# Ten matmuls over ones before x lands, and x turned block by block instead of tile by tile

## The chip, the cores and the metric

The kernel runs on one core of a Trainium2 chip. The metric is the time of one execution on the device in microseconds (us). TensorE, VectorE, ScalarE, GpSimd and SyncE each follow their own list of instructions and wait for each other through semaphores; DMA queues move data between HBM and SBUF.

## The reference

One inference step of one decoder layer over 288 tokens: 256 of a prompt and 8 x 4 of samples with stored state, d_model 1024. Everything is float32.

```python
hn = rmsnorm(x, g_mix)
z = hn @ w_in                                  # 1024 x 5120: xa | u_glu (2 parts) | gate_a | gate_b
y_a, h_last = rglru(causal_dwconv(xa), h0, ...)        # width 4
v = u_glu[..., :D_CONF] * sigmoid(u_glu[..., D_CONF:])
y_b = silu(layernorm(causal_dwconv(v))) @ w_conf_pw + b_conf_pw     # width 31
m = sigmoid(gate_a) * y_a + sigmoid(gate_b) * y_b
h = x + m @ w_out
y = rmsnorm(h + moe(rmsnorm(h, g_ffn), ...), g_final)  # top 4 of 32 experts, clamped SwiGLU
```

where `rmsnorm(x, g) = x * rsqrt(mean(x * x) + eps) * g`. The new convolution and recurrence states are outputs too.

## The kernel before, in words

The tokens lie in three tiles of `acc` [128, 3, 1024]: tiles 0 and 1 are the prompt (128 rows each), tile 2 holds the 32 sample tokens, and its other 96 rows are cleared by VectorE. SyncE loads tiles 0 and 1 (L467), ScalarE's queue g_mix and tile 2 (L745, L746). Behind x, SyncE's queue loads w_in in 1 MB halves of a ring of six slots (L491, L493); the first columns come in two parts, for the upper and the lower rows of w_in.

The projections want x with the channels on the partitions. TensorE therefore turns x against the identity `ident`: channel block k (of NT = 8) of tile i is turned by `turn` (L1072) into PSUM bank k at the columns of tile i. `hn0` to `hn6` fill the banks 0 to 6, `hn7` waits until bank 0 has been emptied. The loops are in L1076 to L1089: for the tiles 2, 0, 1 (TILE_ORDER), each as it lands, the blocks 0 to 6; then block 7 over the three tiles. The turn of tile 1 tells `filled` that a block is complete, since tile 1 comes last.

The norm's factor is not applied before the projection of the first value tile (`va0`, `vb0`). VectorE takes each turned block out of PSUM times g_mix as `hraw` (`take_raw`, L1736). Beside that ScalarE sums the squares of each token (`square`, L756, tile order 2, 0, 1) and takes roots (`root`, L761); VectorE makes the mean (`mean_square`, L1719), the inverse (L1725) and puts it on a diagonal (`factor`, L1741). TensorE spreads the three diagonals over the partitions (`spread_factors`, L1096) between the fourth and the fifth block of `va0`, and VectorE scales `va0`, `vb0` and the eight blocks `hn` with the result. All later projections (`w_in_job`, L1113) read `hn`.

The order on VectorE in this place is written out by hand: the means of tile 2 and 0, the diagonal of tile 2, block 0, the diagonal of tile 0, block 1, the mean of tile 1, block 2, the diagonal of tile 1, blocks 3 to 7. GpSimd builds the constants at the start: four memsets (`ident`, `tri`, `ones`, `ones_h`), two selects, an iota and two additions; TensorE waits for all of them (`s_const` 6) ahead of the first turn, ScalarE for `ones` ahead of a first square root, which loads its table.

After the turns the projections, the two convolutions (VectorE), the recurrence, w_out and the router follow, then the 32 experts. Ring slots for later weights are loaded as TensorE tells that it has used them (`filled` up to w_out, `used` among the experts). PSUM bank 7 (`ps[:, BANKS, :]`) holds the spread factors and later the convolution's sums.

Of the kernel before, what the change touches and what calls it, by code (L numbers as in the profile page):

```python
# [26 lines left out]
P = 128  # L27
D = 1024
NT = D // P
# [3 lines left out]
T = T_P + T_S  # L33
TILES = 3
# [18 lines left out]

EARLY = 8
AHEAD = 5
TILE_ORDER = (2, 0, 1)


BK_GU, BK_D, BK_X, BK_SEL, BK_HT, BK_OUT = 0, 2, 3, 4, 5, 6
BANKS = 7  # L60
# [33 lines left out]
JOB = {name: j for j, (name, _) in enumerate(JOBS)}  # L94
# [7 lines left out]
def build(nc, A, O):  # L102
    with ExitStack() as ctx:
# [8 lines left out]
        acc = sb("acc", [P, TILES, D])  # L112
# [17 lines left out]
        ones_h = sb("ones_h", [P, P], BF16)  # L130
# [36 lines left out]
        hn = by_tile(hn_w)  # L167
# [72 lines left out]
        ps = ctx.enter_context(nc.psum_tensor("ps", [P, 8, 512], F32))  # L240

        def bank(j):
            return ps[:, BK_D if j == JOB["rank"] else j % BANKS, :]
# [27 lines left out]
        filled = sem("psum_filled")  # L271
# [3 lines left out]
        s_const = sem("constants_ready")  # L275
# [125 lines left out]
        def gu_chunk(e, q):  # L401

            return 6 * e - 3 + q - later(e, EARLY + 1) - (type(e) is not int or e > AHEAD + 1)

        def d_chunk(e, q):

            past = type(e) is not int or e > AHEAD or (e, q) == (AHEAD, 1)
            return 6 * e + 7 + q - later(e, EARLY) - past - (4 if type(e) is int and e == E - 1 else 0)
# [53 lines left out]
        with nc.Block() as block:  # L462

            @block.sync
            def _(sp):
# [93 lines left out]
                sp.dma_start(first_down_rows[1], w_down[0, 1, :, 3 * D:4 * D]).then_inc(s_fdr, 16)  # L559
                sp.dma_start(ahead[:, 2 * D:3 * D], w_down[AHEAD, 0, :, 2 * D:3 * D]).then_inc(s_ahead, 16)  # L560
                sp.wait_ge(filled, JOB["logits2"] + 1)
                sp.dma_start(ahead_rows[3], w_down[AHEAD, 0, :, 3 * D:4 * D]).then_inc(s_ahead, 16)
                load_gu(1, 1)
# [4 lines left out]
                for h in range(2):  # L568
                    sp.wait_ge(*((filled, JOB["out11"] + 1) if h else (s_oh, 1)))
                    sp.dma_start(ring[:, slot, h * HALF:(h + 1) * HALF],  # L570
                                 w_up[1, 0, :, h * HALF:(h + 1) * HALF]).then_inc(landed[slot], 16)
                sp.dma_start(ahead[:, 0:2 * D], w_down[AHEAD, 0, :, 0:2 * D]).then_inc(s_ahead, 16)

# [41 lines left out]
            @block.gpsimd  # L615
            def _(pool):

                pool.memset(ident[:], 0.0).then_inc(s_seed, 1)
                pool.memset(tri[:], 1.0).then_inc(s_seed, 1)
                pool.memset(ones[:], 1.0 / D).then_inc(s_const, 1)  # L620
                pool.memset(ones_h[:], 1.0).then_inc(s_const, 1)
                pool.wait_ge(s_seed, 1)
                pool.affine_select(out=ident[:], in_=ident[:], compare_op=ALU.not_equal, fill=1.0, base=0,
                                   pattern=[[-1, P]], channel_multiplier=1).then_inc(s_const, 1)
# [39 lines left out]
                for c in range(0, NT, 2):  # L664
# [14 lines left out]
                    for cc in (c, c + 1):  # L679
# [3 lines left out]
                        for t in range(STEPS):  # L683
                            ins = pool.tensor_tensor(taps_s[:, cc % 2, :, t, :], v[:, :, t:t + KC], w, ALU.mult)
# [59 lines left out]
            def _(act):  # L744
                act.dma_start(g_mix[:], A["g_mix"][0].rearrange("(p k) -> p k", k=NT)).then_inc(s_gain, 16)  # L745
                act.dma_start(acc[0:T_S, 2, :], flat(A["x_sample"])).then_inc(s_x[2], 16)  # L746
                act.wait_ge(s_const, 1)
                act.activation(stat[:, 8 * TILES - 1:], ones[:, 0:1], ACT.Sqrt)
                def empty(name):

# [30 lines left out]
                for c in range(NT):  # L781
                    if c:
                        z = empty(f"va{c}")
# [6 lines left out]
                        z = empty(f"vb{c}")  # L790
# [6 lines left out]
                    if c == 1:  # L797
                        z = empty("sta")[:, 0:NT * 32].rearrange("p (c r) -> p c r", c=NT)
# [3 lines left out]
                        for i in range(4):  # L802
                            z = empty(f"stc{i}")
                            for h in range(2):
                                dst = vx[:, 2 * i + h, HC + T_P:].rearrange("p (s t) -> p s t", s=SEQS)[:, :, 0:HC]
                                ins = act.copy(dst, z[:, h * SEQS * HC:(h + 1) * SEQS * HC].rearrange("p (s t) -> p s t", s=SEQS))
                            ins.then_inc(empt_a, 1)

                for c in range(NT):
                    z = empty(f"xa{c}")  # L810
# [120 lines left out]

                for n, i in enumerate(TILE_ORDER):
                    act.wait_ge(s_neg, n + 1)
# [124 lines left out]
            def _(pe):  # L1058
                def fill(name):

                    j = JOB[name]
                    if j >= BANKS:
                        if emptied_before(j - BANKS, "a"):
                            pe.wait_ge(empt_a, emptied_before(j - BANKS, "a"))
                        if emptied_before(j - BANKS, "v"):
                            pe.wait_ge(empt_v, emptied_before(j - BANKS, "v"))
                    return bank(j)

                def turn(dst, src):

                    k = src.shape[0]
                    return nc.tensor.transpose(dst, src, ident[0:k, 0:k])  # L1072

                pe.wait_ge(s_const, 6)

                def turn_x(k, i):  # L1076
                    n = min(P, T - i * P)
                    ins = turn(bank(JOB[f"hn{k}"])[:, i * P:i * P + n], acc[0:n, i, k::NT])
                    if i == 1:
                        ins.then_inc(filled, 1)  # L1080

                for i in TILE_ORDER:
                    pe.wait_ge(s_x[i], 16)
                    for k in range(BANKS):
                        turn_x(k, i)
                for k in range(BANKS, NT):
                    fill(f"hn{k}")
                    for i in TILE_ORDER:
                        turn_x(k, i)  # L1089

                def spread_factors():

# [77 lines left out]
                z = fill("var")  # L1170
# [13 lines left out]
                for c in range(NT):  # L1184
# [4 lines left out]
                    for m, name in enumerate(("r", "i")):  # L1189
                        z = fill(f"{name}{c}")  # L1190
# [6 lines left out]
                for c in range(NT):  # L1197
                    z = fill(f"pw{c}")
                    for k in range(NT):
                        if c == 0:  # L1200
                            pe.wait_ge(s_s, k + 1)
                        ins = nc.tensor.matmul(z[:, 0:T], w4[k][:, c * P:(c + 1) * P], vc[:, k, :],  # L1202
                                               start=(k == 0), stop=(k == NT - 1))
# [3 lines left out]
                for h in range(2):  # L1207
                    z = fill(f"ho{h}")
                    for c in range(4):
                        ins = turn(z[0:1 + SEQS, c * P:(c + 1) * P], xc[:, 4 * h + c, T_P - 1::STEPS])  # L1210
# [48 lines left out]
                z = fill("out2")  # L1259
                for k in range(NT):  # L1260
                    for c in range(4):
                        ins = nc.tensor.matmul(z[c * T_S:(c + 1) * T_S, 0:256], mt[:, k, 2 * P:T],
                                               w_out_cols(k, c // 2)[:, c % 2 * 256:(c % 2 + 1) * 256],
                                               start=(k == 0), stop=(k == NT - 1))
# [4 lines left out]
                z = fill("out01")  # L1269
                for k in range(NT):  # L1270
# [3 lines left out]
                    ins = nc.tensor.matmul(z[:, :], mt[:, k, 0:P], w_out_cols(k, 1), start=(k == 0), stop=(k == NT - 1))  # L1274
# [59 lines left out]
                z = fill("out11")  # L1334
                for k in range(NT):
# [5 lines left out]
                    ins = nc.tensor.matmul(z[:, :], mt[:, k, P:2 * P], w_out_cols(k, 1), start=(k == 0), stop=(k == NT - 1))  # L1341
                ins.then_inc(filled, 1)
                fill("ht1b")
                z = fill("logits1")
# [3 lines left out]
                for k in range(2):  # L1348
                    ins = turn(za[:, k * P:(k + 1) * P], acc[:, 1, turned_cols(4 + k)])
# [3 lines left out]
                for k in range(2):  # L1353
                    ins = turn(zb[:, k * P:(k + 1) * P], acc[:, 1, turned_cols(6 + k)])
# [6 lines left out]
                for k in range(4, NT):  # L1361
                    if k % 2 == 0:
                        pe.wait_ge(*((s_ta, 1) if k == 4 else (empt_v, EV("ht1b"))))
                    ins = nc.tensor.matmul(z[:, 0:E], h_cm[:, 1, k, :], w_rt[:, k, :], start=False, stop=(k == NT - 1))
# [263 lines left out]
                for h in range(2):  # L1628
                    nc.tensor.matmul(ps[:, BK_X, :], ones[BR:BR + 1, :], gain_row[:, h * 512:(h + 1) * 512],
                                     start=True, stop=True).then_inc(s_gps, 1)  # L1630
# [16 lines left out]
                for q in range(2):  # L1647
                    for n, (lo, hi) in enumerate(LAST_ROWS[q]):
                        pe.wait_ge(s_lastd[q + n], 16)
                        ins = down_rows(1, KQ * q + lo, [ring[:, slots[q], t * D:(t + 1) * D] for t in range(lo, hi)], BK_X)  # L1650
# [44 lines left out]
            def _(dve):  # L1695
# [19 lines left out]
                def mean_square(i, n, sums):  # L1715

                    m = sums + 3 + i
                    dve.wait_ge(s_sq, n)
                    V.tensor_scalar(stat[:, m:m + 1], stat[:, m - 3:m - 2], 1.0 / D, EPS, ALU.mult, ALU.add).then_inc(s_ms, 1)  # L1719
# [13 lines left out]
                def take_raw(ks):  # L1733

                    for k in ks:
                        V.tensor_scalar(hraw[:, k, :], full(f"hn{k}")[:, 0:T], g_mix[:, k:k + 1], None,  # L1736
                                        ALU.mult).then_inc(empt_v, 1)

                def factor(i, n):

                    V.tensor_scalar(inv_diag[:, i, :], ident[:], inverse(i, n, 0), float(D), ALU.mult,  # L1741
                                    ALU.mult).then_inc(s_xn, 1)

                mean_square(2, 1, 0)
                mean_square(0, 2, 0)
                factor(2, 1)
                dve.wait_ge(s_gain, 16)
                take_raw((0,))
                factor(0, 2)
                take_raw((1,))  # L1750
                mean_square(1, 3, 0)
                take_raw((2,))
                factor(1, 3)
                take_raw((3, 4, 5, 6, 7))

                dve.wait_ge(s_inv_sb, 1)
                for k in range(2):
# [1 line left out]
                z = full("va0")  # L1759
# [47 lines left out]
                with dve.Fori(0, NT // 2) as half:  # L1807
# [4 lines left out]
                    for j in range(KC):  # L1812
# [13 lines left out]
                        for n in range(2):  # L1826
# [4 lines left out]
                            else:  # L1831
                                dve.wait_ge(s_conv, base + (2 * (j - 1) + n + 1 + (past if j != KC // 2 else 0)))
                                z = vc[:, c + n, 0:T_P] if j == KC - 1 else y
# [32 lines left out]
                for h in range(2):  # L1866
                    k = slice(4 * h, 4 * h + 4)
# [3 lines left out]
                for h in range(2):  # L1871
                    k = slice(4 * h, 4 * h + 4)
# [5 lines left out]
                for h in range(2):  # L1878
                    k = slice(4 * h, 4 * h + 4)
# [149 lines left out]
                z = full("out11")  # L2029
# [107 lines left out]
                z = full("rank")  # L2137
# [13 lines left out]
                for i in range(TILES):  # L2151
                    ins = V.tensor_scalar(comb[:, i, :], comb[:, i, :], stat[:, 6 + i:7 + i], None, ALU.mult)
# [10 lines left out]
                for c in range(1, 4):  # L2163
                    src = c if c < 3 else 0
                    ins = V.tensor_copy(acc[c * T_S:(c + 1) * T_S, 2, 0:256],
                                        acc[src * T_S:(src + 1) * T_S, 2, c * 256:(c + 1) * 256])
# [145 lines left out]
```

## Time and profile before

| | |
|---|---|
| median of 3 runs | 1175.02 us (1174.56 to 1175.12) |
| span of the profiled execution | 1172.1 us, 15093 instructions |
| TensorE matmul busy | 1104.1 us (94%) |
| TensorE weight loads busy | 504.0 us (43%) |
| VectorE busy | 418.6 us (36%) |
| ScalarE busy | 167.6 us (14%) |
| GpSimd busy | 80.8 us (7%) |
| DMA | 439.85 MB, mean 375 GB/s |
| HBM | 376 GB/s over the span |

The span goes from the first to the last instruction of one execution that was taken with the hardware profiler; a run's time is more than it by what lies around the program (the median run by 2.9 us). Matmuls are pipelined and their ends are modelled, so the intervals between starts tell TensorE's pace, not the durations. PE in a row is TensorE's matmul, PEld its weight load, DVE VectorE, ACT ScalarE, POOL GpSimd, SP SyncE; a q behind the name is the engine's queue of DMA issues.

### The profile page before, as it was taken

The page shows a single profiled execution, that of the slowest core. Times are in us where ns is not written, and L with a number is a line of the kernel's source. Part 1 is how long each engine was busy: PE and PEld are TensorE (multiplying, and loading weights), DVE is VectorE, ACT ScalarE, POOL GpSimd, SP SyncE. Part 2 cuts the span into 40 slices and gives each one's busy share as a digit, 9 for nine tenths or more (in the row PEclk, how much of TensorE's full clock was granted, in tenths as well). Part 3 has the DMA queues.
Part 4 walks back from the last instruction along what each step waited for, and adds up shares of the span by engine and source line. Part 5 has one row for each costly group of instructions (what it writes and reads, how often), then busy time and mean ns, then how long its engine had stood idle before and what let it go on. Part 6 is the DMA issues. An engine that isn't in the chain of part 4 may idle for free.

```text
span 1172.1 us, 15093 instructions
## 1 busy us (share of the span) xinstructions
PE 1104.1 (94%) x5694; PEld 504.0 (43%) x5696; DVE 418.6 (36%) x988; ACT 167.6 (14%) x333; POOL 80.8 (7%) x128
## 2 busy tenths in 40 slices
PE   8999999999999999999999989898989898989896
PEld 6777777653333434333434333333333333333332
DVE  5999999463121222212122222122222222222213
ACT  4111064230101000010001000000000000000003
POOL 3765110000000000000000000000000000000000
PEclk9999999999999999999999999999999999999999
DMA  9984434679999999999999999999999999999994
GB/s 287 320 277 158 158 111 171 264 265 403 417 428 428 426 428 428 428 420 429 428 429 429 429 427 429 428 428 428 429 428 428 428 427 429 428 429 428 428 428 197
DMA packets 59908, 439.85 MB, mean 375 GB/s; under 512 B 5754, under 2 KB 28538, under 8 KB 34766
## 3 DMA queue, kind: packets, MB, share of 16 engines
q1 hardware_dynamic: 58734, 436.94, 91.0%
q0 software_dynamic: 944, 2.25, 0.7%
q8 instruction: 26, 0.43, 0.2%
q10 hardware_dynamic: 192, 0.14, 0.0%
q14 instruction: 12, 0.10, 0.0%
HBM read 437.73 MB, written 2.43 MB: 376 GB/s over the span
## 4 chain that ended last, share of the span: by engine, by line
PE 73%; DMA 25%; ACT 1%; issue 0%; DVE 0%; SPq 0%; ACTq 0%; DVEq 0%
PE ps L1434 28%; DMA ring<-in_w_gate 20%; PE ps L1113 13%; PE ps L1494 12%; PE ps L1534 5%; PE ps L1381 3%; PE ps L1202 3%; DMA ring<-in_w_down 2%; PE ps L1072 2%; DMA ring<-in_w_up 2%; PE ps L1225 1%; PE ps L1420 1%; PE ps L1538 1%; PE ps L1191 1%; PE ps L1341 1%; PE ps L1274 1%
## 5 line engine op out<-in xcount | busy, mean ns | idle before, releaser
L1434 PE MATMUL ps<-ring,ws 128*64 128x512 f32 x2032 | 460.0, 597 | 33.1 <-DMA ring<-in_w_up 19.1
L1434 PEld LDWEIGHTS ps<-ring,ws 128*64 128x64 f32 x2032 | 140.9, 137 | 318.1 <-issue 248.5
L1494 PE MATMUL ps<-ring,ws 128*64 128x512 f32 x968 | 218.3, 595 | 7.0 <-DMA ring<-in_w_down 7.0
L1113 PE MATMUL ps<-ws,ring 128*128 128x288 f32 x640 | 156.6, 406 | 0.0
L1113 PEld LDWEIGHTS ps<-ws,ring 128*128 128x128 f32 x640 | 121.3, 190 | 33.3
L1494 PEld LDWEIGHTS ps<-ring,ws 128*64 128x64 f32 x968 | 66.2, 136 | 126.9 <-issue 108.0
L2112 DVE TENSOR_TENSOR acc<-ps,acc 128x1024 f32<-128x1024 f32 x30 | 36.7, 1225 | 187.3 <-PE ps L1534 187.3
L2089 DVE TENSOR_SCALAR ws<-ps 128x512 f32<-128x512 f32 x32 | 22.1, 689 | 210.3 <-PE ps L1434 210.3
L1834 DVE SCALAR_TENSOR_TENSOR ps<-ws,par,ps 128x256 f32<-128x256 f32 x232 | 91.7, 482 | 0.1
L2094 DVE TENSOR_SCALAR ws<-ps 128x512 f32<-128x512 f32 x32 | 22.1, 690 | 162.9 <-PE ps L1434 162.9
L961 ACT COPY ws<-ps 64x512 f32<-64x512 f32 x62 | 36.0, 580 | 256.2 <-PE ps L1494 255.8
L942 ACT COPY ws<-ps 128x512 f32<-128x512 f32 x32 | 18.8, 587 | 295.1 <-PE ps L1072 295.1
L1534 PE MATMUL ps<-ws 128*128 128x512 f32 x120 | 59.5, 618 | 0.0
L1381 PEld LDWEIGHTS ps<-ws 128*128 128x128 bf16 x720 | 47.6, 114 | 12.2 <-issue 12.2
L1381 PE MATMUL ps<-ws 128*128 128x128 bf16 x720 | 50.5, 220 | 0.0
L740 POOL TENSOR_TENSOR ws<-acc,ws 128x512 f32<-128x512 f32 x1 | 1.3, 1274 | 642.8 <-DVE acc L2217 642.8
L2075 DVE TENSOR_TENSOR ws<-ps,g_ffn_c 128x512 f32<-128x512 f32 x30 | 20.7, 691 | 61.6 <-PE ps L1383 61.6
L952 ACT COPY ws<-ps 128x384 f32<-128x384 f32 x16 | 7.7, 479 | 238.0 <-PE ps L1072 238.0
L1072 PEld LDWEIGHTS ps<-ident,ws 128*128 128x128 f32 (+5 forms) x224 | 26.9, 178 | 27.2 <-issue 26.7
L1534 PEld LDWEIGHTS ps<-ws 128*128 128x128 f32 x120 | 20.3, 189 | 38.7 <-issue 38.7
L1072 PE MATMUL ps<-ident,ws 128*128 128x128 f32 (+5 forms) x224 | 33.7, 287 | 0.0
L1202 PE MATMUL ps<-ws,ring 128*128 128x288 f32 x128 | 31.2, 406 | 0.0
(287 smaller groups left out, 701.4 us busy)
## 6 DMA issues: line engine op xcount, KB each, us to landing
ring<-in_w_up SPq DMA_DIRECT2D x62, 2048.0 KB, 24.2
ring<-in_w_gate SPq DMA_DIRECT2D x61, 2048.0 KB, 24.6
ring<-in_w_down SPq DMA_DIRECT2D x58, 2048.0 KB, 23.7
ring<-in_w_in SPq DMA_DIRECT2D x19, 1024.0 KB, 12.7
ring<-in_w_conf_pw SPq DMA_DIRECT2D x4, 1024.0 KB, 6.3
ring<-in_w_out SPq DMA_DIRECT2D x4, 1024.0 KB, 6.4
ring<-in_w_down SPq DMA_DIRECT2D x4, 1024.0 KB, 8.1
ring<-in_w_gate SPq DMA_DIRECT2D x4, 1024.0 KB, 8.3
```

The lines of the kernel that those rows point to most:

```text
L961: ins = act.copy(y_e[d * CAP:(d + 1) * CAP, h * 512:(h + 1) * 512], ps[h * CAP:(h + 1) * CAP, bk, :])
L1072: return nc.tensor.transpose(dst, src, ident[0:k, 0:k])
L1113: ins = nc.tensor.matmul(z[:, 0:T], w[:, k, i * P:(i + 1) * P], x[:, k, :], start=(k == 0), stop=(k == NT - 1))
L1202: ins = nc.tensor.matmul(z[:, 0:T], w4[k][:, c * P:(c + 1) * P], vc[:, k, :], start=(k == 0), stop=(k == NT - 1))
L1381: nc.tensor.matmul(z, h_split[:, s, i, cols(t)], sel[:, i].rearrange("p b s -> p (b s)"), start=(s == 0 and i == 0), stop=False)
L1434: ins = nc.tensor.matmul(ps[h * CAP:(h + 1) * CAP, bk + q // 2, :], x_e[:, KQ * (q % 2) + t, b, :], w[:, t, h * 512:(h + 1) * 512], start= ...
L1494: ins = nc.tensor.matmul(ps[h * CAP:(h + 1) * CAP, bk, :], hid_t[:, b, k % KQ, k // KQ, :], w[:, h * 512:(h + 1) * 512], start=False, stop ...
L1534: ins = nc.tensor.matmul(ps[:, bk + h, :], sel_t[:, i * P:(i + 1) * P], y_e[:, h * 512:(h + 1) * 512], start=True, stop=True)
L1834: V.scalar_tensor_tensor(z, x, w, y, ALU.mult, ALU.add).then_inc(s_conv, 1)
L2089: V.tensor_scalar(g_e, pair_ps(0, k), LIMIT, None, ALU.min).then_inc(s_gc, 1)
L2094: V.tensor_scalar(u_e, pair_ps(1, k), LIMIT, -LIMIT, ALU.min, ALU.max).then_inc(s_uc, 1)
L2112: ins = V.tensor_tensor(acc[:, i, :], ps[:, bk:bk + 2, :].rearrange("p h n -> p (h n)"), acc[:, i, :], ALU.add)
```

## The change

TensorE waits for the first constant and multiplies `ones_h` (bfloat16) with its first column, broadcast to 512 columns, ten times into bank 7. For that, GpSimd sets `ones_h` first, and ScalarE waits for two constants instead of one, so that `ones` is among them. TensorE then waits for all three tiles of x and turns each block over the tiles 0, 1, 2. VectorE takes blocks of x between the steps of the statistics in a new order.

```diff
+WARM = 10
@@ gpsimd
+                pool.memset(ones_h[:], 1.0).then_inc(s_const, 1)
                 pool.memset(ident[:], 0.0).then_inc(s_seed, 1)
                 pool.memset(tri[:], 1.0).then_inc(s_seed, 1)
                 pool.memset(ones[:], 1.0 / D).then_inc(s_const, 1)
-                pool.memset(ones_h[:], 1.0).then_inc(s_const, 1)
@@ scalar
-                act.wait_ge(s_const, 1)
+                act.wait_ge(s_const, 2)
@@ tensor
+                pe.wait_ge(s_const, 1)
+                for _ in range(WARM):
+                    nc.tensor.matmul(ps[:, BANKS, :], ones_h[:], ones_h[:, 0:1].to_broadcast([P, 512]), start=True, stop=True)
                 pe.wait_ge(s_const, 6)
 
-                def turn_x(k, i):
-                    n = min(P, T - i * P)
-                    ins = turn(bank(JOB[f"hn{k}"])[:, i * P:i * P + n], acc[0:n, i, k::NT])
-                    if i == 1:
-                        ins.then_inc(filled, 1)
-
-                for i in TILE_ORDER:
+                for i in range(TILES):
                     pe.wait_ge(s_x[i], 16)
-                    for k in range(BANKS):
-                        turn_x(k, i)
-                for k in range(BANKS, NT):
-                    fill(f"hn{k}")
-                    for i in TILE_ORDER:
-                        turn_x(k, i)
+                for k in range(NT):
+                    z = fill(f"hn{k}")
+                    for i in range(TILES):
+                        n = min(P, T - i * P)
+                        ins = turn(z[:, i * P:i * P + n], acc[0:n, i, k::NT])
+                    ins.then_inc(filled, 1)
@@ vector
-                mean_square(2, 1, 0)
-                mean_square(0, 2, 0)
-                factor(2, 1)
                 dve.wait_ge(s_gain, 16)
                 take_raw((0,))
+                mean_square(2, 1, 0)
+                take_raw((1, 2))
+                mean_square(0, 2, 0)
+                take_raw((3,))
+                factor(2, 1)
                 factor(0, 2)
-                take_raw((1,))
+                take_raw((4,))
                 mean_square(1, 3, 0)
-                take_raw((2,))
+                take_raw((5,))
                 factor(1, 3)
-                take_raw((3, 4, 5, 6, 7))
+                take_raw((6, 7))
```

## Rows read from the trace of the kernel before

**Rows 1.** The page, the chain that ended last, by engine.

```profile
PE 73%; DMA 25%; ACT 1%; issue 0%; DVE 0%; SPq 0%; ACTq 0%; DVEq 0%
```

**Rows 2.** Chain in order of time, 0 to 14 us: start, length, what.

```profile
1.23 4.36 DMA acc<-in_x_sample
...
5.72 4.79 PE ps L1072 x24
```

**Rows 3.** Waits of TensorE, 13 to 240 us: us in total, times, longest.

```profile
PE ps L1262 <- issue: 0.4, 1, 0.4
```

**Rows 4.** Windows: length, busy (and count) by engine, granted clock, DMA share, GB/s.

```profile
230.00:260.00 30.00, 28.86 (x179) 18.28 (x180) 17.97 (x53) 11.24 (x24) 0.00 (x0) 1.00 0.65 237
...
390.00:450.00 60.00, 58.56 (x337) 22.98 (x335) 13.51 (x31) 6.15 (x11) 0.00 (x0) 1.00 1.01 428
```

**Rows 5.** Timeline of the start: start, length, instructions.

```profile
1.25 0.41 SPq L467 DMA_DIRECT2D acc<-in_x_prompt  x1
...
5.69 0.85 PEld L1072 LDWEIGHTS ps<-ident,acc 32*128 32x128 f32 x7 [5.38 <-issue]
```

**Rows 6.** DMA of L467, the issue at 1.25 us alone.

```profile
DMA to landing us min/median/max: 5.0/5.0/5.0
```

**Rows 7.** Timeline of GpSimd.

```profile
0.79 0.20 POOL L618 MEMSET ident<- 128x128 f32 x1 [0.29 <-POOLq L2302]
```

**Rows 8.** Chain in order of time, whole span, one piece.

```profile
304.86 6.87 PE ps L1434 x32
```

**Rows 9.** Waits of TensorE over the span.

```profile
PE ps L1434 <- DMA ring<-in_w_gate: 13.6, 18, 1.5
```

**Rows 10.** Timeline of TensorE's matmuls in three stretches.

```profile
7.09 2.77 PE L1072 MATMUL ps<-ident,acc 128*128 128x128 f32 x12
...
10.36 2.11 PE L1113 MATMUL ps<-ws,ring 128*128 128x288 f32 x8
...
28.64 1.39 PE L1072 MATMUL ps<-ident,ws 120*128 120x120 f32 x12
```

**Rows 11.** Window of the turns of tiles 0 and 1.

```profile
6.60:9.78 3.18, 3.18 (x15) 2.85 (x14) 1.75 (x8) 2.65 (x8) 0.25 (x1) 1.00 1.10 348
```

**Rows 12.** Timeline of TensorE, changes of height at the slow pace.

```profile
6.61 0.69 PE L1072 MATMUL ps<-ident,acc 128*128 128x128 f32 x2
...
9.44 0.42 PE L1072 MATMUL ps<-ident,acc 128*128 128x128 f32 x1
...
9.79 0.18 PEld L1072 LDWEIGHTS ps<-ident,acc 32*128 32x128 f32 x1 [0.33 <-issue]
...
10.03 0.18 PEld L1072 LDWEIGHTS ps<-ident,acc 128*128 128x128 f32 x1
```

**Rows 13.** Timeline of TensorE, changes of height at the fast pace.

```profile
10.25 0.19 PEld L1113 LDWEIGHTS ps<-ws,ring 128*128 128x128 f32 x1
...
12.63 0.28 PE L1096 MATMUL ps<-ws,ones 128*128 128x128 f32 x1
...
12.83 0.18 PEld L1096 LDWEIGHTS ps<-ws,ones 32*128 32x128 f32 x1
...
28.23 0.47 PE L1072 MATMUL ps<-ident,ws 32*128 32x32 f32 x2
...
28.38 0.14 PEld L1072 LDWEIGHTS ps<-ident,ws 120*128 120x128 f32 x1
...
28.54 0.37 PE L1072 MATMUL ps<-ident,ws 120*128 120x120 f32 x2
```

**Rows 14.** Timeline of ScalarE and VectorE, 8 to 13 us.

```profile
8.33 1.04 ACT L756 ACTIVATE ws<-acc 128x1024 f32<-128x1024 f32 x1
...
10.61 0.29 DVE L1741 TENSOR_SCALAR ws<-ident,stat 128x128 f32<-128x128 f32 x1
...
10.81 2.21 DVE L1736 TENSOR_SCALAR ws<-ps,g_mix_c 128x288 f32<-128x288 f32 x5
```

## The prediction

> **What bounds the kernel now.** I read the page's chain of waits first: 73% of the span is TensorE, 25% DMA [rows 1]. So TensorE sets the pace in part of the kernel and the stream of expert weights in the rest, and I need to know on which side of that border the change lies and what crosses it. The chain in order of time, cut to the start, shows three pieces before the first projection matmul: the load of x_sample until 5.59 us, then the 24 turns of x (L1072), and then the matmuls of L1113 [rows 2]. The waits of TensorE between 13 and 240 us hold one entry, 0.4 us: once the projections run, nothing but its own work delays it [rows 3]. The windows by stage say what happens to a delay later: DMA is at 0.65 between 230 and 260 us (the ring waits until TensorE frees slots), and at 1.01 with 428 GB/s between 390 and 450 us [rows 4]. From there the stream sets the time, but its start was set by TensorE's progress. So a shift d of the first projection matmul should reach the end as d, about 1:1. That is the whole lever; all that follows computes d.
>
> **When the turns can start.** The old order begins with tile 2 (x_sample): landed 1.23 + 4.36 = 5.59, first weight load 5.69, so 0.10 from landing to work [rows 2, 5]. The new loop waits for all three tiles first, and the last to land is the second x_prompt tile: issued 1.25, 5.0 us to land, 6.25 [rows 5, 6]. The turns then start at 6.25 + 0.10 = 6.35, 0.6 later than now. The order of the DMAs is not touched, so I move no landing. Price: +0.6, which the turns themselves must win back.
>
> **What the ten matmuls do.** Ones for them are GpSimd's first memset instead of its fourth: 0.79 + 0.20 = 0.99 [rows 7]. The other memsets move by 0.14, the select behind all of them does not, so ident and ScalarE's table come as before, long ahead of 5.6. One pass of 512 columns takes 6.87/32 = 0.215 us late in the kernel [rows 8], at half pace 0.43; ten passes last 4.3 us, from 1.06 to 5.36, before x is there. They write a bank that nobody reads before the factors. Their own cost is nothing, covered by the flight of x; with a gap of 1.0 us behind them. That gap should not cost the pace again: waits of up to 1.5 us for the ring leave it, at a granted clock of 1.00 [rows 4, 9].
>
> What they buy: between 7.09 and 9.86, twelve turns of 128 columns come every (2.77 - 0.42)/11 = 0.214 us; at 28.64, twelve turns of 120 columns come every (1.39 - 0.27)/11 = 0.102 us [rows 10]. That is a factor of two, 1.2 against 2.4 GHz. The granted clock printed for 6.60 to 9.78 is 1.00 [rows 11], so in this first stretch the column is no witness and the pace is. TensorE had worked from 5.72 and had the fast pace when L1113 began at 10.36, where eight passes of 288 columns come every (2.11 - 0.41)/7 = 0.243 us [rows 10]. So some 4.4 us of work came ahead of the rise, and the ones are 4.3 us. I take the fast pace for all 24 turns, with a doubt priced below.
>
> **What the new order of turns costs.** Now 21 turns go tile by tile: 7 of tile 2 with 32 rows, 7 of tile 0, 7 of tile 1, and only hn7 mixes. Afterwards every block is two turns of 128 rows and one of 32 rows: 16 changes of height in place of three. The trace shows what a change costs.
> At half pace: turn of 128 rows starts 9.44, the 32-row weight load only at 9.79 (0.35 in place of 0.21), the next 128-row load at 10.03 (0.24); after a change the second of two tall turns starts at 6.61 + 0.69 - 0.42 = 6.88, 0.28 after the load. A block is 0.28 + 0.35 + 0.24 = 0.87 [rows 12].
> At full pace: the factor matmul of 128 rows starts 12.63, the 32-row load at 12.83 (0.20); a 32-row turn starts 28.23, the next tall load at 28.38 (0.15, and 0.03 from its own load to its start, 0.18 in all); from that load to the second turn 28.54 (0.16, 0.17 for 128 columns). A block is 0.17 + 0.20 + 0.18 = 0.55 [rows 13]. Without the changes it would be 0.11 + 0.11 + 0.06 = 0.28.
> Eight blocks: 8 x 0.55 = 4.40. The bounds are 8 x 0.28 = 2.2 (the changes free) and 8 x 0.87 = 6.9 (no fast pace); I take 4.40 because its three terms are direct rows.
> The Trainium skill, "TensorEngine Tiling (Array Packing)", Key Properties, says that changing the tiling mode drains TensorE. The rows above are what the trace has for it, 0.1 us each; by the rule every block pays two drains, and an estimate by it alone has no number.
> The same skill, "TensorE: Matmul & The Clock Gate", Part 4, says that turns don't count as work for the clock. The trace disagrees: only turns had run when the pace had doubled by 10.36. By that rule the turns would have stayed slow into the projections, and here the ones alone would have to bring the pace; its time is that of the late pace below.
>
> **Sum.** Weight load of the first projection matmul now 10.25 [rows 13]. Afterwards 6.35 + 4.40 = 10.75. d = +0.50 us.
>
> **Is TensorE then held by anything else?** VectorE takes a block in 0.51, at 0.43 intervals (five in 2.21), and now the statistics lie between them [rows 14]. Followed instruction by instruction with the durations of now: block 0 full at 6.95 and taken 7.06; blocks 1 and 2 at 7.7 and 8.2; the mean of tile 0, which ScalarE's root waits for, at 8.7; so ScalarE's square of tile 1 (1.04) starts at 9.1 instead of 8.33 and has its sum at 10.3; mean of tile 1 at 10.7, its root, then the last diagonal of 0.29 ready at about 11.7 (now 10.61 + 0.29 = 10.90) [rows 14]. TensorE asks for it after four blocks of va0, 10.75 + 8 x 0.243 = 12.69: covered by 1.0. Blocks 6 and 7 are taken by 12.6 and needed from 14.6. So the statistics, 0.8 later, cost nothing; if TensorE were quick they would become the wait. Nothing else is queued behind these waits; va1's scaled blocks and the convolution follow va0 and vb1 at the old distance. Weights only get more time to land.
>
> **Time.** The profiled execution has a span of 1172.1; the median of the runs is 1175.02, 2.9 more, which I carry over. 1175.02 + 0.50 = 1175.5 (span 1172.6).
>
> **The rivals.**
> Late pace: the ones do not bring it before the turns (4.3 us of work is a shade less than the 4.4 that went before the rise now, and 1.0 us of idle follows). If it comes when it does now, between 10.03 and 10.36, say 10.2, (10.2 - 6.35)/0.87 = 4.4 blocks are slow and 3.6 x 0.55 = 2.0 follow: 12.1, d = +1.9, 1176.9. If it stays away through all eight, 6.35 + 6.9 = 13.3, d = +3.0, 1178.0. For it: the margins. Against: the ones are denser than turns. Chance 0.24.
> Cheap changes (the other side): a change of height costs less between turns than in the rows, which stand singly. It decides at (10.25 - 6.35)/8 = 0.49 us a block; below that the kernel is faster. But the gain is capped: with blocks at 0.28 the factors, then ready near 11.6, hold TensorE, which now reaches its first factor matmul at 10.36 + 7 x 0.243 and one more, 12.06 at the load, so d = -0.4 and 1174.6. A before that usually gets the fast pace later than in its profile comes out on this side too, at half a microsecond for each microsecond. Against: two rows agree on the drain. Chance 0.15.
> No shift: the stream of weights takes the half microsecond up, since its start hangs on several slots; 1175.0. Chance 0.08.
> Something later falls otherwise, in the ring or the clock, by a few us either way: 0.03, nothing in the trace speaks for it.
> The forecast itself has 0.50, with its own range 1174.9 to 1176.2.
>
> **Chances.** About 0.2%, 2.35 us, is what a measurement of this kernel tells from no change. Only the far end of the late pace (over +2.35, from its 0.24 some 0.06) and half of the unnamed case pass it upwards: slower 0.08. Faster by 2.35 is out of reach of the 16 changes, at 0.1 each, so only the unnamed case reaches it: 0.03. Same 0.89. The range: 0.50 + 0.08 + most of the cheap case and the first half of the late one give 1174.4 to 1177.0.
>
> **What would show it right or wrong.** Turns: 24 in about 4.4 us from 6.35, the first L1113 load near 10.75; 32-row loads 0.20 after the tall turn's start. Wrong if the intervals inside a block are 0.21 (late pace), if TensorE waits for L1741 before L1096 (statistics), or if the chain at the start holds something other than the second tile's landing. Wrong in the premise if the first projection moves by d and the end does not.

## The result

The changed kernel takes 1178.65 us (median of 6, 1177.86 to 1179.15) against 1174.50 us (median of 6, 1173.73 to 1175.12): 4.15 us more, a ratio of 1.0035 with a 95% interval of 1.0025 to 1.0045. It is slower by more than the 2.35 us that I had named as the bound. The forecast was 1175.5 (+0.5), with a range of 1174.4 to 1177.0, and the measured time lies outside it.

The page of the changed kernel, its head, the row of slices for the granted clock and the chain by engine:

```profile
span 1177.0 us, 15113 instructions
...
PEclk8999999999999999999999999999999999999999
...
PE 73%; DMA 25%; ACT 1%; issue 0%; DVE 0%; SPq 0%; ACTq 0%; DVEq 0%
```

The profiled execution took 1178.57 us, 1.6 more than its span. The shares of the chain are those of before [rows 1]. What is new is the 8 in the first slice of the granted clock. The chain in order of time, pieces that answer to [rows 2] and [rows 8] (start, length, what):

```profile
1.25 5.13 DMA acc<-in_x_prompt
6.63 6.28 PE ps L1073 x24
...
308.75 6.87 PE ps L1432 x32
...
1125.56 3.67 PE ps L1432 x16
1129.24 26.96 DMA ring<-in_w_down
...
1164.10 3.67 PE ps L1654 x8
```

The piece that began at 304.86 begins at 308.75: 3.89 later. So a shift in the first microseconds reaches the experts whole. At the very end the ring changes it. The same last pieces in the kernel before:

```profile
1122.15 3.67 PE ps L1434 x16
1125.83 25.54 DMA ring<-in_w_down
...
1159.27 3.67 PE ps L1656 x8
```

The shift is 3.41 at 1125.56 and 4.83 at 1164.10, since the last load of w_down took 26.96 us in one execution and 25.54 in the other. All of the 3.89 comes from the first 16 us. TensorE's matmuls there (start, length, instructions):

```profile
1.05 4.40 PE L1077 MATMUL ps<-ones_h 128*128 128x512 bf16 x10 [1.05 <-POOL ones_h L619]
6.63 6.28 PE L1073 MATMUL ps<-ident,acc 128*128 128x128 f32 x24 [1.18 <-DMA acc<-in_x_prompt]
12.84 3.51 PE L1111 MATMUL ps<-ws,ring 128*128 128x288 f32 x8
```

and the same stretch in windows (length, busy and count of PE, PEld, DVE, ACT, POOL, then the granted clock, DMA share, GB/s):

```profile
0.50:5.27 4.77, 4.22 (x10) 1.34 (x10) 3.09 (x6) 1.49 (x2) 1.81 (x9) 1.00 0.69 230
5.27:8.68 3.41, 2.23 (x11) 1.59 (x11) 1.10 (x4) 2.47 (x5) 0.00 (x0) 1.00 1.05 344
8.68:12.10 3.42, 3.42 (x13) 1.88 (x14) 3.04 (x13) 1.44 (x4) 2.27 (x5) 0.50 1.10 349
12.10:15.51 3.41, 3.41 (x9) 2.30 (x10) 1.01 (x3) 0.00 (x0) 3.28 (x7) 0.50 1.10 323
15.51:20.00 4.49, 4.49 (x22) 3.59 (x21) 1.53 (x5) 1.68 (x2) 0.00 (x0) 1.00 1.13 288
```

The reader is to see three things. The ones run in 4.40 us, as worked out. The first turns run at the fast pace, with a granted clock of 1.00 (2.4 GHz) until 8.68, and then it is 0.50 (1.2 GHz) between 8.68 and 15.51, although TensorE turns blocks and later multiplies all that time without a wait; its last wait was the 1.18 us ahead of the first turn. (The 1.00 printed ahead of 5.27 is what I had distrusted before: ten passes of 512 columns in 4.4 us are the slow pace.) And so the first six projection passes run slow: eight passes take 3.51 us here and took 2.11 [rows 10].

Inside a block, the fast second block and the slow sixth (timeline, single instructions):

```profile
7.24 0.19 PEld L1073 LDWEIGHTS ps<-ident,acc 128*128 128x128 f32 x1
7.46 0.27 PE L1073 MATMUL ps<-ident,acc 128*128 128x128 f32 x1
7.66 0.18 PEld L1073 LDWEIGHTS ps<-ident,acc 32*128 32x128 f32 x1
7.88 0.19 PEld L1073 LDWEIGHTS ps<-ident,acc 128*128 128x128 f32 x1
...
10.24 0.19 PEld L1073 LDWEIGHTS ps<-ident,acc 128*128 128x128 f32 x1
10.51 0.42 PE L1073 MATMUL ps<-ident,acc 128*128 128x128 f32 x1
10.86 0.18 PEld L1073 LDWEIGHTS ps<-ident,acc 32*128 32x128 f32 x1 [0.33 <-issue]
11.10 0.19 PEld L1073 LDWEIGHTS ps<-ident,acc 128*128 128x128 f32 x1
```

A fast block is 0.22 + 0.20 + 0.22 = 0.64 us (7.24 to 7.88), a slow one 0.27 + 0.35 + 0.24 = 0.87 (10.24 to 11.10, rounded), the latter as in [rows 12].

The shift of 3.89 in parts: the first turn starts at 6.63 instead of 5.72, +0.91; the turns take 12.84 - 6.63 = 6.21 instead of 10.36 - 5.72 = 4.64, +1.57; six projection passes at the slow pace take 2.86 (12.84 to 15.70) instead of 6 x 0.243 = 1.46, +1.40. Sum +3.88.

### The profile page after: what moved, and what is told of

Same layout as the page of the kernel before. It is cut to its first block, busy times and chain, and to the rows that moved or that the text cites. A ratio compares the mean times of both kernels' runs of the same rounds, so it can differ in the third digit from the quotient of the medians.

```text
span 1177.0 us, 15113 instructions
## 1 busy us (share of the span) xinstructions
PE 1112.0 (94%) x5704; PEld 505.1 (43%) x5706; DVE 418.9 (36%) x988; ACT 167.6 (14%) x333; POOL 80.9 (7%) x128
## 4 chain that ended last, share of the span: by engine, by line
PE 73%; DMA 25%; ACT 1%; issue 0%; DVE 0%; SPq 0%; ACTq 0%; DVEq 0%
PE ps L1432 28%; DMA ring<-in_w_gate 20%; PE ps L1111 13%; PE ps L1492 12%; PE ps L1532 5%; PE ps L1379 3%; PE ps L1200 3%; DMA ring<-in_w_down 2%; PE ps L1073 2%; DMA ring<-in_w_up 2%; PE ps L1223 1%; PE ps L1418 1%; PE ps L1536 1%; PE ps L1189 1%; PE ps L1339 1%; PE ps L1272 1%
```

## The experiments

Two theories went into the first four runs. A change of height is a 32-row turn behind a 128-row one, or the other way round. **Thin turns**: block by block, with two changes of height a block, TensorE's work is too thin to keep or to raise the fast pace. **Gap**: the idle time between the ones and the first turn took the pace away. All comparisons are with the kernel before, run beside each of them (medians 1174.64 to 1174.75).

### The ones alone, turns tile by tile

```diff
 (kernel before; ones_h is set first, and ScalarE waits for two constants)
+                pe.wait_ge(s_const, 1)
+                for _ in range(WARM):      # WARM = 10
+                    nc.tensor.matmul(ps[:, BANKS, :], ones_h[:], ones_h[:, 0:1].to_broadcast([P, 512]), start=True, stop=True)
                 pe.wait_ge(s_const, 6)
```

> The kernel before, with the ten matmuls over ones alone added; the turns stay tile by tile and VectorE keeps its old order. Two theories of the changed kernel's +4.1 us. Thin turns: turns block by block, with a change of height twice a block, are too thin for TensorE to keep the fast pace that the ones brought. Gap: the 1.3 us of idle time between the ones and the first turn took the pace away. Both expect the fast pace here from 5.3 us on, since tile 2 lands at 5.6 and the gap is 0.3: the 24 turns take about 2.4 us instead of 4.6 and are done near 8.4; TensorE then waits at the factor matmuls for the last diagonal at 10.9 instead of reaching them at 12.06, so the time is 1.1 us under the kernel before. If it is 0.5 us or more above it, both fall, and the ones themselves cost something.

Measured: 1174.29 us, ratio 0.9995 (0.9986 to 1.0004): no difference. TensorE:

```profile
5.83 2.69 PE L1073 MATMUL ps<-ident,acc 32*128 32x32 f32 x21 [0.46 <-DMA acc<-in_x_sample]
9.20 0.71 PE L1073 MATMUL ps<-ident,acc 32*128 32x32 f32 x3 [0.69 <-DVE ws L1740]
10.06 2.18 PE L1117 MATMUL ps<-ws,ring 128*128 128x288 f32 x8 [0.15 <-issue]
```

The fast pace came and held; 21 turns took 2.69 us. But block 7 then waited 0.69 for bank 0: VectorE's old order puts the take of block 0 (L1740) behind two means and a diagonal. The projections start only 0.3 earlier. So the expected 1.1 us was wrong by a wait that the slow turns had covered.

### The changed kernel without the ones

```diff
 (changed kernel)
-                pe.wait_ge(s_const, 1)
-                for _ in range(WARM):
-                    nc.tensor.matmul(ps[:, BANKS, :], ...)
```

> The changed kernel without the ten matmuls over ones. Thin turns: all eight blocks run slow, 0.87 us each from about 6.6, first projection matmul at 13.5, and the projections start slow too, since such turns don't raise the pace; shift at 20 us of +4.5 to +5.5 against before, time +5. Gap: turns raise the pace as they do in the kernel before, some 4.4 us after the first, so five blocks slow and three at 0.64, first projection matmul at 13.0, and at the fast pace: +2.7.

Measured: 1179.29 us (median of 5), 4.6 over before in median, ratio 1.0036 (1.0023 to 1.0050). TensorE:

```profile
6.75 6.97 PE L1073 MATMUL ps<-ident,acc 128*128 128x128 f32 x24 [6.75 <-DMA acc<-in_x_prompt]
13.66 4.21 PE L1108 MATMUL ps<-ws,ring 128*128 128x288 f32 x8
```

All eight blocks are slow, and eight projection passes still take 4.21 us instead of 2.11; the first fast ones come at 19.3, 5.7 us behind the turns. In the kernel before, turns without changes of height had brought the fast pace before 10.36 [rows 10]; here seven microseconds of turns did not. That is the thin turns' case: there is no gap behind ones here.

### Tile 2 turned whole

```diff
 (changed kernel)
+                pe.wait_ge(s_zero, 3)
                 for i in range(TILES):
                     pe.wait_ge(s_x[i], 16)
 ...
-                        n = min(P, T - i * P)
-                        ins = turn(z[:, i * P:i * P + n], acc[0:n, i, k::NT])
+                        ins = turn(z[:, i * P:i * P + P], acc[0:P, i, k::NT])
```

> The changed kernel with tile 2 turned whole, 128 rows by 128 columns (its 96 cleared rows too; the extra columns of the bank are read by nobody), after a wait for the three clears: the same order of blocks, with no change of height. Thin turns: the fast pace holds, a turn every 0.11 us, 24 of them done 2.7 us after 6.6, at 9.3; TensorE then waits for the last diagonal at about 11.7 instead of reaching the factors at 12.06; 0.4 us under before. Gap: the pace falls near 8.7 as in the changed kernel, the turns end at 9.7 and the projections run slow until 12 to 15 us: +1 to +2.5 us.

Measured: 1173.78 us, ratio 0.9992 (0.9983 to 1.0001): 0.9 under before in median, 4.9 under the changed kernel, with more columns to turn.

```profile
3.58 1.48 PE L1077 MATMUL ps<-ones_h 128*128 128x512 bf16 x4
6.49 2.91 PE L1073 MATMUL ps<-ident,acc 128*128 128x128 f32 x24 [1.42 <-DMA acc<-in_x_prompt]
9.23 2.11 PE L1111 MATMUL ps<-ws,ring 128*128 128x288 f32 x8
11.35 1.02 PE L1094 MATMUL ps<-ws,ones 128*128 128x128 f32 x6
```

The gap ahead of the turns is 1.42 us here, longer than the changed kernel's 1.18, and the pace holds: eight passes in 2.11. The order of the blocks, the late start and VectorE's new order are all the changed kernel's. So none of these three makes the loss without the changes of height.

### 14 ones instead of ten

```diff
-WARM = 10
+WARM = 14
```

> The changed kernel with 14 matmuls over ones in place of ten: they reach to about 6.2 to 7.0 us, so no gap is left ahead of the first turn. Thin turns: the pace falls all the same within the turns or the projections start slow; about the changed kernel's time, +3 to +4.5 us. Gap: the pace holds, eight blocks of 0.64 from at most 7.0, first projection matmul near 12.0 at the fast pace: +1.7 us.

Measured: 1176.24 us, ratio 1.0013 (1.0004 to 1.0022), from 1175.30 to 1179.23. The median, +1.56, is where the gap theory put it (+1.7) and below what the thin turns were to give (+3 to +4.5): filling the gap took back 2.6 of the 4.15 us. The windows of the profiled execution (1176.69 us) show something else:

```profile
4.81:8.20 3.39, 2.90 (x14) 1.65 (x12) 0.79 (x3) 2.30 (x5) 0.00 (x0) 1.00 1.05 332
8.20:11.64 3.44, 3.44 (x18) 2.58 (x16) 3.15 (x13) 1.53 (x5) 2.03 (x4) 1.00 1.10 348
11.64:15.05 3.41, 3.41 (x8) 2.52 (x8) 1.04 (x3) 0.00 (x0) 3.41 (x8) 0.50 1.10 330
```

With the gap down to 0.49 us the pace held through the turns, yet it fell behind them, at 11.64, after 5.1 us of thin turns without a wait. So in this execution the thin turns took the pace although TensorE had not waited since 6.58, and the slow projections followed. That the fastest executions, at 1175.3, kept the pace is likely but not shown: only this one was profiled. Both theories hold in part: the changes of height are needed for the loss, and the gap makes it larger.

### The turns tile by tile with VectorE's new order

The changed kernel with the loops of the kernel before (`turn_x`, tile by tile). 

> The changed kernel with the turns tile by tile in the old order (2, 0, 1): the ones and VectorE's new order stay. In the run with the ones and VectorE's old order, block 7 waited in TensorE's queue from 8.4 to 9.2 us until VectorE had taken block 0, which stood behind three steps of the statistics. If that wait ate the gain, here block 0 is taken by 8.3, the turns end by 9.0 and TensorE reaches the factors when the last diagonal is there, near 11.3 in place of 12.06: 0.7 us under the kernel before. If the gain of the ones is eaten by something else, the time stays with the kernel before, as in the run with the old order.

Measured: 1174.99 us, ratio 0.9999 (0.9990 to 1.0008), 1172.95 to 1175.64.

```profile
7.05 4.55 PE L1073 MATMUL ps<-ident,acc 32*128 32x32 f32 x24 [1.69 <-DMA acc<-in_x_sample]
11.39 2.38 PE L1117 MATMUL ps<-ws,ring 128*128 128x288 f32 x8
```

The wait for bank 0 is gone, but in this execution x_sample landed late and left a gap of 1.69 us. The granted clock was 0.50 from 8.51 and 1.00 again from 11.9, half a microsecond into the projections, whose eight passes took 2.38 us. So a gap before tile by tile turns can cost the pace too. That limits what I say of the gap: it isn't innocent, it is not enough to explain the changed kernel. The run shows one thing more. It does the changed kernel's very 24 turns, 32-row ones included, in another order, with three changes of height in place of 16; even with the turns starting at 7.05 and at the slow pace from 8.51, they took 4.55 us instead of 6.28, and the median is +0.24 instead of +4.15. So it is not the 32-row turns as such but their mixing with the tall ones.

### A version with everything early

```diff
 (changed kernel; turns tile by tile in the order 0, 2, 1; WARM = 8)
 scalar
-                square(2, junk, 0)          # squares and roots in tile order 2, 0, 1
 ...
+                square(0, junk, 0)          # squares and roots in tile order 0, 2, 1
 ...
 vector (in place of the changed kernel's order)
+                mean_square(0, 1, 0)
+                mean_square(2, 2, 0)
+                take_raw((0, 1, 2))
+                mean_square(1, 3, 0)
+                take_raw((3,))
+                factor(0, 1)
+                factor(2, 2)
+                factor(1, 3)
+                take_raw((4, 5, 6, 7))
```

> A version meant to win: eight ones; the turns tile by tile in the order in which x lands (0, 2, 1), tile 0 from 4.5 us on; ScalarE's squares in the same order, the first at 4.2 while TensorE still multiplies ones; VectorE takes the means as they come, blocks 0 to 2, the last mean, block 3, the three diagonals, blocks 4 to 7. If the start is bound as the traces say (x's last tile at 6.3, then turns, four blocks of the first projection, the diagonals), the first projection matmul starts near 8.2 and the factors near 10.2: 1.9 us under before. If the loss of the changed kernel has another cause than the pace during the turns, this one does no better than the kernel before.

Measured: 1173.92 us, ratio 0.9995 (0.9986 to 1.0004): 0.8 under before in median where 1.9 was expected, and no win that can be told. x_sample again landed late in the profiled execution, the turns of tiles 2 and 1 began at 6.90 and the first projection pass at 9.69, not 8.2; the granted clock was 0.50 from 8.51 to 11.92, so the eight passes took 3.21 us. The wait for x_sample, in the middle of the turns, had been 1.15 us.

### Tall blocks without the ones

> The changed kernel with tile 2 turned whole and without the ones: blocks with no change of height that start slow. Thin turns: such turns are dense, so they raise the pace some 4.4 us after the first, as the turns of the kernel before do: 24 x 0.214 from 6.5, first projection matmul at 11.4 to 11.6, +1.1 us. With the changes of height the same kernel was at +4.6. If the late start and the order of blocks alone made that loss, it stays near +4.6 here.

Measured: 1175.62 us, ratio 1.0004 (0.9995 to 1.0013), +0.9 in median. TensorE turns in 5.36 us from 6.72, at the slow pace, and the eight passes behind take 2.57 instead of 2.11: the fast pace comes some two passes into them, against 5.7 us of slow matmuls behind the thin turns. This closes a table of four, each the median less that of the kernel before beside it:

| | ten ones | none |
|---|---|---|
| tile 2 with 32 rows (16 changes of height) | +4.15 | +4.6 |
| tile 2 turned whole (no change) | -0.9 | +0.9 |

The changes of height cost 5.05 with the ones and 3.7 without. The ones are worth 1.8 ahead of dense turns and 0.5 ahead of thin ones. The two versions with tile 2 turned whole are not told apart from the kernel before: each interval holds 1.

### Tall blocks with early squares

> The changed kernel with tile 2 turned whole and the ten ones, and with ScalarE's squares in the order in which x lands (0, 2, 1) and VectorE's steps arranged to it: the last diagonal should be ready near 10.0 instead of 11.2, so that TensorE, through with four blocks of the first projection at 11.2, waits for nothing: 0.2 us under the run with the tall tile alone, 0.9 to 1.0 under before. A smaller step than that says that the diagonals were not the wait there.

Measured: 1174.07 us, ratio 0.9995 (0.9986 to 1.0004), 0.7 under before in median and not the expected 0.9 to 1.0. The last diagonal was ready at 10.35, and TensorE reached the factors without a wait, at 11.41 in this execution; x landed 0.2 later than in the run with the tall tile alone, as much as the step was to bring. Not told apart.

### Blocks in pairs

```diff
 (changed kernel)
+                for k in range(0, NT, 2):
+                    z = [fill(f"hn{k + m}") for m in range(2)]
+                    for i in range(2):
+                        for m in range(2):
+                            turn(z[m][:, i * P:(i + 1) * P], acc[:, i, k + m::NT])
+                    for m in range(2):
+                        turn(z[m][:, 2 * P:T], acc[0:T_S, 2, k + m::NT]).then_inc(filled, 1)
```

> The changed kernel with its turns in pairs of blocks: tiles 0 and 1 of both blocks, then tile 2 of both, so that 8 changes of height stand in place of 16; all else stays. Known by now: +4.1 us with 16 changes, -0.9 with none. Drain alone (each change costs its 0.15 to 0.2 us and the pace has nothing to do with it): halfway in the turns' own length, some 2.5 us of drains becoming 1.3, so about 1.3 us under the changed kernel, +2.8. Pace: the work between changes is twice as long, so the fast pace may hold through the turns in part of the executions, and then the slow projections go too: +0.5 to +2, with a wide spread over the executions.

Measured: 1176.66 us, ratio 1.0023 (1.0014 to 1.0032), +2.0: about halfway between 16 changes and none.

```profile
6.74 4.83 PE L1073 MATMUL ps<-ident,acc 128*128 128x128 f32 x24 [1.51 <-DMA acc<-in_x_prompt]
11.50 3.95 PE L1112 MATMUL ps<-ws,ring 128*128 128x288 f32 x8
```

The turns take 4.83 us instead of 6.28, but the projections still start slow (3.95 for eight): the granted clock was 0.50 from 8.23 to 15.06. That rules out the drains alone, by which the clock was to have no part; the median is at the upper end of what the pace was to give. Eleven executions lie in two groups, six at 1176.4 to 1176.7 and five at 1177.8 to 1178.3.

### Ones between the blocks

```diff
 (changed kernel, behind each block)
                     ins.then_inc(filled, 1)
+                    nc.tensor.matmul(ps[:, BANKS, :], ones_h[:], ones_h[:, 0:1].to_broadcast([P, 512]), start=True, stop=True)
```

> The changed kernel with one more matmul over ones (512 columns) behind every block of turns, eight in all. It adds work to TensorE's queue ahead of the first projection, 8 x 0.22 = 1.7 us at the fast pace, and takes no change of height away. Pace: with dense work between the thin turns the fast pace holds; blocks of 0.64 + 0.22 from 6.6 us, first projection matmul near 13.5 and at the fast pace, a shift of +3.2 in place of +3.9: no slower than the changed kernel, up to 0.7 us faster. Drain alone: the added work comes on top, +5.8 against the kernel before.

Measured: 1179.92 us, ratio 1.0036 (1.0026 to 1.0046), +5.3 in median; three of eleven executions at 1175.3 to 1176.6, eight at 1179.0 to 1180.7. In the profiled one the granted clock fell at 8.69 all the same and stayed at 0.50 until 18.9:

```profile
12.10:15.50 3.40, 3.40 (x13) 1.88 (x12) 1.83 (x5) 0.16 (x1) 3.16 (x7) 0.50 1.10 316
15.50:18.90 3.40, 3.40 (x9) 2.37 (x8) 0.07 (x1) 0.00 (x0) 0.00 (x0) 0.50 1.14 335
```

My expectation failed for most executions: one matmul a block does not hold the pace. A wait of 1.30 us for x_sample stood ahead of the turns in this execution, so it does not tell the gap's part from the turns'. That executions of one program lie 4 us apart in two groups suggests how much hangs on the pace, but no execution of the fast group was profiled.

### Tall blocks, early squares, 12 ones

> The version with tile 2 turned whole and the squares in the order of landing, with 12 ones in place of ten, to leave less of a gap ahead of the turns where x lands late. If the gap costs the pace in some executions there, the spread narrows and the median falls by 0.2 to 0.5 us, to 1.0 us or more under the kernel before. If not, it stays where it was, 0.7 under.

The version meant is that of "Tall blocks with early squares".

Measured: 1173.45 us, ratio 0.9992 (0.9983 to 1.0001), all but one execution between 1173.0 and 1174.1. The best median of all, 1.2 under before; the interval still touches 1, so I don't call it a win. The median fell by 0.5 as expected, but the spread did not narrow clearly (1173.01 to 1175.58 against 1172.90 to 1175.95).

## Why the prediction was wrong

**What bounds the kernel, and 1:1.** Right in part. From where the factors are spread (16.18 for 12.30, 3.88) to 309 us (3.89) the shift passes whole. But the start of the first projection matmul was not "the whole lever": its weight load moved by 2.59 (12.84 for 10.25), and the slow passes behind it added the rest.

**When the turns start.** Right in kind, +0.66 expected and +0.91 found: x's second tile landed 0.13 later than in the profile of before (6.38 for 6.25), and from there the first weight load took 0.22 (6.60), not 0.10 [rows 5, 6].

**The time carried over.** A run of the changed kernel takes 1.6 us more than its span, not 2.9. If that held before as well, the profiled execution of the kernel before was some 1.3 us quicker than the median of its runs, and that went into the 2.9. With six runs its median is 1174.50 instead of 1175.02.

**What a block costs.** The term was mis-sized: 0.55 predicted, 0.64 measured. The drains at the change to 32 rows were right (0.20). Too short were the two terms that I had taken from turns of other forms late in [rows 13]: from the tall load to the second turn 0.22 for 0.17, from the 32-row load to the next tall one 0.22 for 0.18. Eight blocks: 0.7 us. With this and the start alone the kernel would have been some 1.5 us slower and inside the range.

**The pace.** This is the step that failed: "I take the fast pace for all 24 turns." The ones did bring it before the first turn, as planned. I had asked only whether it would rise in time and whether the gap would cost it, and answered the second with waits between dense matmuls [rows 9]. I never asked whether the new turns would keep it. At a slow block of 0.87 in place of 0.64, five of eight blocks cost 1.1 us more, and the projections 1.40. So the 3.88 are the forecast's 0.50, 0.25 of later start, 0.7 of longer blocks, 1.1 of slow blocks and 1.40 of slow passes (0.08 too much in all, because the forecast counted from weight loads and not from matmuls). The rival of the late pace priced slow turns, with another cause. Its first case (+1.9) has the pace back before the projections; its second (+3.0) lets it stay away through all eight blocks and stops there. The slow passes that must follow, 1.4 us here, were missing; with them it is +4.4. None of its cases has the pace come in time and go again.

The trace of the kernel before held a warning that [rows 9] hide. They tell the longest waits that left the pace, not the shortest behind which it fell. Around 516 us TensorE waits twice for ScalarE, with short work between (timeline, and the window that follows):

```profile
516.54 1.12 PE L1629 MATMUL ps<-bias,ones 1*128 1x512 f32 x2 [0.84 <-ACT ws L985]
518.65 0.59 PE L1420 MATMUL ps<-bias,ws 96*64 96x512 bf16 x2 [0.99 <-ACT ws L985]
...
518.70:522.20 3.50, 3.50 (x10) 1.31 (x12) 0.00 (x0) 0.00 (x0) 1.29 (x4) 0.51 0.98 417
```

Two waits of under 1.0 us with little work between them, and the granted clock is half behind them, where waits of up to 1.5 us between dense matmuls had left it. All the profiled executions have such a slow stretch at this place. So the length of the wait alone does not decide; what TensorE does around it seems to, which no run here tests.

**The rule on draining.** The Trainium skill, "TensorEngine Tiling (Array Packing)", Key Properties, says that a change of tiling mode drains the engine; the traces fit that, with 0.20 us from a tall turn's start to the 32-row load where 0.11 stands between dense turns. I had cited it for its direct price; its second price was the clock. On the other rule (the Trainium skill, "TensorE: Matmul & The Clock Gate", Part 4, turns don't count as work) the runs speak against it for tall turns and for it with thin ones. Without the ones, 5.36 us of dense turns had the pace back two passes into the projections, where 6.97 us of thin ones left it away for 5.7 us more. With the ones, dense turns kept it and thin ones lost it. So turns count here, but not every kind of them.

**The statistics.** Right: the last diagonal came at 11.83 + 0.29 = 12.12 (forecast 11.7) and TensorE waited for none. Also right that quick turns would make them the wait: with the tall tile, the last diagonal was ready at 11.21, and the factor matmuls started at 11.35, where the passes alone would have let them start at 9.23 + 8 x 0.243 = 11.17.

**Cheap changes, and the chances.** The opposite of this rival is true: a block took 0.64 at the fast pace, and 0.49 was its border. I gave slower by over 0.2% a chance of 0.08 because I took the front's length as the only lever and had no bound for a fast pace lost again.

**What stays open.** How thin is too thin: a matmul over ones behind each block didn't help in eight of eleven executions, and a gap of 1.4 us did no harm ahead of tall turns, but one of 1.15 and one of 1.7 did ahead of 32-row turns. Every trace here is one execution, and the moment at which the clock rose or fell differs between them. The parts (drain against clock) were not separated by a run either: the split 1.57 and 1.40 is read from one execution of each kernel.

## What to carry to other kernels

Count how densely an order of instructions keeps TensorE at work, not only how long it takes: two changes of tile height per block cost 0.3 us a block directly (0.64 against 0.34 in the run with the tall tile, 2.74/8) and the clock besides, together 3.7 to 5 us here. Padding a short tile to full height (turning 96 cleared rows too) removed both. Keeping the short tile's turns together (+0.24 with the ones) did nearly as much. And when a sum assumes a clock level, carry both levels through to the stage behind it, where it may still be slow.

## What the runs showed of the hardware

The granted clock can fall while TensorE works without a wait: from 1.00 to 0.50 at 8.68 in the changed kernel, 2 us behind its last wait, and at 11.64 with 14 ones, behind 5.1 us of turns with changes of height and no wait among them. It stayed down for 6.8 us in the changed kernel and for 10.2 us with ones between the blocks. In the kernel before it fell at 518.7 us behind waits of 0.84 and 0.99 us, where waits of 1.5 us between dense matmuls left it. And x_sample's landing, issued at 1.2 us in all, took 4.3 to 5.7 us to come in the profiled executions, enough to eat what most of these versions were to win.
